# The last stage without GpSimd, its sample rows by column groups, its last tile in halves

### Which function is being tuned?

```python
def rmsnorm(x, g):
    xf = x.astype(jnp.float32)
    ms = jnp.mean(xf * xf, axis=-1, keepdims=True)
    return (xf * lax.rsqrt(ms + EPS)).astype(x.dtype) * g
...
    # hybrid_layer: three gated branches (z_a: RG-LRU, z_b: short conv, z_c: cross-attention)
    g = jax.nn.sigmoid(mg)
    g_a, g_b, g_c = jnp.split(g, N_BRANCH, axis=-1)
    y = (g_a * z_a + g_b * z_b + g_c * z_c) @ w_out
    return x + y, new_h, new_lru_buf, new_sc_buf
...
    y_prompt = rmsnorm(xp, final_norm_g)      # (8, 2048, 1024)
    y_sample = rmsnorm(xs, final_norm_g)      # (128, 1, 1024)
```

### Which lines change?

In the last stage the two small GpSimd operations of each tile are replaced by a logarithm and an exponential on ScalarE, with the factor 1/1024 moved into the square. The closing waits of SyncE are cut to the DMAs that store results (calls marked `True`; the calls for `o_lc`, `o_sc`, `o_pk`, `o_pv` and `o_T` are marked too). The sample rows come fourth instead of last; their 1,024 output columns are spread as four groups of 256 over four groups of 32 partitions (16 of the 32 rows are the last prompt rows again), so their sum of squares is gathered over the four groups by a matmul with a mask. Input and output of the sample rows get that layout on the host. The last prompt tile is worked in two halves of 512 columns with separate PSUM banks, and its scaling is shared by ScalarE and VectorE. The order "addition before the scaling of the tile ahead" is turned round for tiles up to 12.

```diff
@@ -66,6 +66,7 @@
         self.sems = {}
         self.streams = {}
         self.dma_cnt = {}
+        self.stored = {}
 
     def add_stream(self, key, sem):
         self.sems[key] = sem
@@ -134,11 +135,13 @@
             for out, in_ in pairs:
                 eng.dma_start(out=out, in_=in_).then_inc(sems[semkey], 16)
         st.ops.append(run)
+        if stores:
+            self.stored[semkey] = self.dma_cnt[semkey]
         self._done((semkey, self.dma_cnt[semkey]), reads, writes)
 
     def finish(self, block):
-        for k, v in self.dma_cnt.items():
-            if v and self.streams["sp"].seen.get(k, 0) < v:
+        for k, v in self.stored.items():
+            if self.streams["sp"].seen.get(k, 0) < v:
                 self.streams["sp"].ops.append(lambda e, k=k, v=v: e.wait_ge(self.sems[k], v))
         ss = self.streams
 
...
@@ -1187,39 +1193,129 @@
         m_xc = [Mem(f"xg{i}", m_gB.off + i * 4096, 1024, F32) for i in range(6)]
         m_yr = [Mem(f"yr{i}", m_uT.off + i * 4096, 1024, F32) for i in range(6)]
         m_fgb = Mem("fgb", m_uT.off + 6 * 4096, 1024, F32)
-        m_jk = Mem("jk", m_uT.off + 7 * 4096, 1024, F32)
+        m_jk = Mem("jk", m_uT.off + 7 * 4096, 512, F32)
+        m_fgs = Mem("fgs", m_uT.off + 7 * 4096 + 2048, 256, F32)
+        m_xs = Mem("xs4", m_gA.off, 256, F32)
+        m_ys = Mem("ys4", m_gA.off + 1024, 256, F32)
+        m_msk = Mem("msk", m_gA.off + 2048, 128, F32)
+        m_jk2 = Mem("jk2", m_gA.off + 4096, 1024, F32)
+        m_yl, m_yg = Mem("yl", m_gA.off + 8192, 1024, F32), Mem("yg", m_gA.off + 12288, 1024, F32)
         xaring, xgring, yrring = ring("xa", m_xa, True), ring("xg", m_xc, True), ring("yr", m_yr, True)
-        dsem("fgb")
-        fgb = m_fgb.ap
+        for k in ("fgb", "fgs", "xs4", "ys4"):
+            dsem(k)
+        fgb, msk, xs4, ys4 = m_fgb.ap, m_msk.ap, m_xs.ap, m_ys.ap
         G.dma("sp", [(fgb, final_norm_g.partition_broadcast(128))], 524288, [], [m_fgb.t], PF - 40, "fgb")
-        last = None
-        for ti in range(17):
-            nr = 128 if ti < 16 else TS
+        RS = 1.0 / math.sqrt(D)
+
+        def square(src, col, reads, prio):
+            n = src.shape[1]
+            G.act(lambda e: e.activation(out=m_jk.ap[:, 0:n], in_=src, func=AF.Square, scale=RS, accum_out=stat[:, col:col + 1]), n + 225,
+                  reads, [m_jk.t, t_st[col]], prio)
+
+        def power(col, prio, src=None, other=None):
+            st = stat[:, col:col + 1]
+            t_in = [t_st[col]] if src is None else [src.tok]
+            G.act(lambda e: e.activation(out=st, in_=st if src is None else src.ap[:, 0:1], func=AF.Ln,
+                                         bias=cst[:, 0:1] if other is None else stat[:, other:other + 1], scale=1.0), 1,
+                  t_in + ([m_cst.t] if other is None else [t_st[other]]), [t_st[col]], prio, LN)
+            G.act(lambda e: e.activation(out=st, in_=st, func=AF.Exp, scale=-0.5), 1, [t_st[col]], [t_st[col]], prio, LN)
+
+        def tile_in(ti, x_):
+            G.dma("sp", [(lambda: x_.ap, xp[ti * 128:(ti + 1) * 128, :])], 524288, [], [x_.tok], PF + min(ti, 16) * 3.5 - 80, None)
+
+        def tile_mm(ti, b, ap):
             c0 = ti * 128
-            P = PF + ti * 3.5
-            src, dst = (xp[c0:c0 + 128, :], y_p[c0:c0 + 128, :]) if ti < 16 else (xs[:, :], y_s[:, :])
+            return [lambda e, k=k: e.matmul(ap(), mT[:, k, c0:c0 + 128], wo[:, k, b * 512:(b + 1) * 512],
+                                            start=(k == 0), stop=(k == KC - 1)) for k in range(KC)]
+
+        def tile_reads(c0, c1):
+            return [t_mT[j][u] for j in range(8) for u in range(NU) if u * UW < c1 and c0 < (u + 1) * UW] + t_wo
+
+        def whole_tile(ti, P, last):
             x_, y_, ps = Handle(xaring if ti % 10 < 4 else xgring), Handle(yrring), Handle(PS)
             col = 20 + ti
-            G.dma("sp", [(lambda x_=x_, nr=nr: x_.ap[0:nr, :], src)], nr * 4096, [], [x_.tok], P - 80, None)
-
-            def mm(k, b, ps=ps, nr=nr, c0=c0):
-                return lambda e: e.matmul(ps.ap[0:nr, b * 512:(b + 1) * 512], mT[:, k, c0:c0 + nr], wo[:, k, b * 512:(b + 1) * 512],
-                                          start=(k == 0), stop=(k == KC - 1))
-            us = [u for u in range(NU) if u * UW < c0 + nr and c0 < (u + 1) * UW]
-            G.pe([mm(k, b) for b in range(2) for k in range(KC)], 3.46, [t_mT[j][u] for j in range(8) for u in us] + t_wo, [ps.tok], P)
-            res = G.dve(lambda e, ps=ps, y_=y_, x_=x_, nr=nr: e.scalar_tensor_tensor(
-                out=y_.ap[0:nr, :], in0=ps.ap[0:nr, :], scalar=0.5, in1=x_.ap[0:nr, :], op0=ALU.mult, op1=ALU.add), 1024,
-                [ps.tok, x_.tok], [y_.tok], P - 20)
+            tile_in(ti, x_)
+            G.pe([f for b in range(2) for f in tile_mm(ti, b, lambda b=b: ps.ap[:, b * 512:(b + 1) * 512])], 3.46,
+                 tile_reads(ti * 128, ti * 128 + 128), [ps.tok], P)
+            res = G.dve(lambda e: e.scalar_tensor_tensor(out=y_.ap, in0=ps.ap, scalar=0.5, in1=x_.ap, op0=ALU.mult, op1=ALU.add), 1024,
+                        [ps.tok, x_.tok], [y_.tok], P - 20)
+            if last is not None and ti < 13:
+                G.after(last, res)
+            G.act(lambda e: e.activation(out=m_jk2.ap, in_=y_.ap, func=AF.Square, scale=RS, accum_out=stat[:, col:col + 1]), 1024 + 225,
+                  [y_.tok], [m_jk2.t, t_st[col]], P)
+            power(col, P - 10)
+            parts = 2 if ti == 14 else 1
+            for b in range(parts):
+                h = slice(b * 1024 // parts, (b + 1) * 1024 // parts)
+                fin = G.dve(lambda e, h=h: e.scalar_tensor_tensor(
+                    out=y_.ap[:, h], in0=y_.ap[:, h], scalar=stat[:, col:col + 1], in1=fgb[:, h], op0=ALU.mult, op1=ALU.mult),
+                    1024 // parts, [y_.tok, t_st[col], m_fgb.t], [y_.tok], P + 5 * (parts - 1))
+            G.dma("sp", [(y_p[ti * 128:(ti + 1) * 128, :], lambda: y_.ap)], 524288, [y_.tok], [], P, None, True)
+            return fin
+
+        def sample_tile(P, last):
+            col = 36
+            for a in range(4):
+                G.dve(lambda e, a=a: e.tensor_copy(
+                    msk[32 * a:32 * a + 32, :].rearrange("p (b c) -> p b c", b=4),
+                    ident[32 * a:32 * a + 32, 32 * a:32 * a + 32].unsqueeze(1).to_broadcast([32, 4, 32])), 128,
+                    [m_ident.t], [m_msk.t], P - 60)
+            G.dma("sp", [(xs4, xs_q[:, :])], 131072, [], [m_xs.t], P - 50, "xs4")
+            G.dma("sp", [(m_fgs.ap[32 * g:32 * g + 32, :], final_norm_g[g * 256:(g + 1) * 256].partition_broadcast(32)) for g in range(4)],
+                  131072, [], [m_fgs.t], P - 50, "fgs")
+            ps, ps2 = Handle(PS, 1), Handle(PS, 1)
+            G.pe([lambda e, k=k, g=g: e.matmul(ps.ap[32 * g:32 * g + 32, 0:256], mT[:, k, TT - 32:TT], wo[:, k, g * 256:(g + 1) * 256],
+                                               start=(k == 0), stop=(k == KC - 1)) for k in range(KC) for g in range(4)], 1.1,
+                 tile_reads(TT - 32, TT), [ps.tok], P)
+            res = G.dve(lambda e: e.scalar_tensor_tensor(out=ys4, in0=ps.ap[:, 0:256], scalar=0.5, in1=xs4, op0=ALU.mult, op1=ALU.add), 256,
+                        [ps.tok, m_xs.t], [m_ys.t], P - 20)
             if last is not None:
                 G.after(last, res)
-            G.act(lambda e, y_=y_, nr=nr, col=col: e.activation(out=m_jk.ap[0:nr, :], in_=y_.ap[0:nr, :], func=AF.Square,
-                                                                accum_out=stat[0:nr, col:col + 1]), 1024 + 225,
-                  [y_.tok], [m_jk.t, t_st[col]], P)
-            rstd(col, nr, P)
-            last = G.dve(lambda e, y_=y_, nr=nr, col=col: e.scalar_tensor_tensor(
-                out=y_.ap[0:nr, :], in0=y_.ap[0:nr, :], scalar=stat[0:nr, col:col + 1], in1=fgb[0:nr, :], op0=ALU.mult, op1=ALU.mult), 1024,
-                [y_.tok, t_st[col], m_fgb.t], [y_.tok], P)
-            G.dma("sp", [(dst, lambda y_=y_, nr=nr: y_.ap[0:nr, :])], nr * 4096, [y_.tok], [], P, None)
+            square(ys4, col, [m_ys.t], P)
+            G.pe([lambda e: e.matmul(ps2.ap[:, 0:1], msk, stat[:, col:col + 1], start=True, stop=True)], 0.4,
+                 [m_msk.t, t_st[col]], [ps2.tok], P)
+            power(col, P, ps2)
+            fin = G.dve(lambda e: e.scalar_tensor_tensor(out=ys4, in0=ys4, scalar=stat[:, col:col + 1], in1=m_fgs.ap, op0=ALU.mult,
+                                                         op1=ALU.mult), 256, [m_ys.t, t_st[col], m_fgs.t], [m_ys.t], P)
+            G.dma("sp", [(y_s[:, :], ys4)], 131072, [m_ys.t], [], P, "ys4", True)
+            return fin
+
+        def last_tile(ti, P, last):
+            x_, yl, yg = Handle(xaring if ti % 10 < 4 else xgring), m_yl.ap, m_yg.ap
+            tile_in(ti, x_)
+            ty, tg_ = [m_yl.tok(f"yl{b}") for b in range(2)], [m_yg.tok(f"yg{b}") for b in range(2)]
+            for b in range(2):
+                ps = Handle(PS, 1)
```

(54 more changed lines are left out.)

### Where does the old version spend its time?

The page is one execution under the profiler, slowest core; times in us unless marked ns, Lnnn a source line. Parts: engine busy times, 40 slices in busy tenths (PEclk is TensorE's granted clock), DMA queues, the critical chain, the costliest instruction groups (busy, mean ns, idle before and its releaser), DMA issues.

```text
span 747.2 us, 12918 instructions; the slowest of 8 cores (745.6 to 747.2 us)
## 1 busy us (share of the span) xinstructions
PE 707.8 (95%) x4727; PEld 450.9 (60%) x4727; DVE 399.5 (53%) x382; ACT 335.8 (45%) x419; POOL 217.6 (29%) x302
## 2 busy tenths in 40 slices
PE   1899999999999999999999999999999999999992
PEld 1566666656566566566666666666666666664441
DVE  2445337947469469549694988533132222215664
ACT  3465478585796696894832112121212121122331
POOL 4554001002004002002041627262546343223221
PEclk9999999999999999999999999999999999999997
DMA  8994922123222112211142586832674725066642
GB/s 189 262 220 102 168 57 29 29 29 43 29 29 43 30 29 31 41 25 27 21 96 41 129 197 162 144 57 37 92 106 63 105 40 78 8 211 221 242 170 89
DMA packets 28927, 69.49 MB, mean 93 GB/s; under 512 B 3376, under 2 KB 7408, under 8 KB 28608
## 3 DMA queue, kind: packets, MB, share of 16 engines
q0 software_dynamic: 18000, 31.60, 29.1%
q1 hardware_dynamic: 10864, 37.06, 14.8%
HBM read 90.53 MB, written 9.82 MB: 134 GB/s over the span
## 4 chain that ended last, share of the span: by engine, by line
PE 91%; ACT 4%; DMA 2%; issue 1%; DVE 1%; POOL 0%; SPq 0%; POOLq 0%; ACTq 0%; DVEq 0%
PE PP L643 72%; PE PP L1206 8%; PE PP L686 6%; PE PP L987 2%; DMA R<-xp 2%; ACT R L839 1%; PE PP L733 1%; PE PP L917 1%; PE PP L979 1%; ACT R L721 0%; ACT R L843 0%; ACT R L880 0%; ACT L843 0%; DVE R L736 0%; PE PP L1103 0%
## 5 line engine op out<-in xcount | busy, mean ns | idle before, releaser
L643 PE MATMUL PP<-R 128*128 128x344 bf16 x3768 | 558.4, 309 | 6.0 <-ACT R L839 4.3
L643 PEld LDWEIGHTS PP<-R 128*128 128x128 bf16 x3768 | 366.3, 98 | 196.7 <-issue 16.3
L1158 ACT ACTIVATE R<-PP 128x688 f32<-128x688 f32 x72 | 53.6, 744 | 209.8 <-PE PP L643 197.6
L1167 DVE SCALAR_TENSOR_TENSOR R<-R,PP 128x688 f32<-128x688 f32 x72 | 62.2, 869 | 136.8 <-PE PP L643 128.8
L135 POOL DMA_DIRECT2D R<-w_in x68 | 37.8, 556 | 274.6 <-PE PP L643 240.1
L1206 PE MATMUL PP<-R 128*128 128x512 bf16 (+1 forms) x272 | 59.0, 379 | 0.0
L686 PE MATMUL PP<-R 128*128 128x344 bf16 x336 | 54.2, 319 | 3.8 <-DVE R L736 3.2
L1171 POOL TENSOR_TENSOR R<-R 128x688 f32<-128x688 f32 x24 | 41.1, 1721 | 41.8 <-DVE R L1167 35.0
L1176 POOL TENSOR_TENSOR R<-R 128x688 bf16<-128x688 f32 x24 | 40.8, 1720 | 18.6 <-DVE R L1167 18.2
L826 DVE SCALAR_TENSOR_TENSOR R<-R 128x2048 f32<-128x2048 f32 x18 | 42.3, 2350 | 7.2 <-ACT R L823 6.2
L1206 PEld LDWEIGHTS PP<-R 128*128 128x128 bf16 (+1 forms) x272 | 26.4, 97 | 32.2 <-issue 0.4
(11 more groups left out here) (119 smaller groups left out, 584.4 us busy)
## 6 DMA issues: line engine op xcount, KB each, us to landing
R<-w_in POOLq DMA_DIRECT2D x68, 256.0 KB, 4.0
R<-xp SPq DMA_DIRECT2D x32, 512.0 KB, 9.8
R<-ck SPq DMA_DIRECT2D x16, 512.0 KB, 4.5
y_p<-R SPq DMA_DIRECT2D x16, 512.0 KB, 2.8
R<-cv POOLq DMA_DIRECT2D x16, 256.0 KB, 6.9
R<-w_out POOLq DMA_DIRECT2D x8, 256.0 KB, 8.5
R<-xa_wo POOLq DMA_DIRECT2D x14, 128.0 KB, 4.8
R<-lru_wo POOLq DMA_DIRECT2D x8, 192.0 KB, 3.9
```

Of the source, the lines that this page charges most:

```text
L643: return lambda e: e.matmul(ps.ap[:, b * 512:b * 512 + BLK], lhs(k), rhs[:, k, c:c + BLK], start=(k == 0), stop=(k == nk - 1))
L1158: G.act(lambda e, ps=pg[u], th_=th_: e.activation(out=b3(th_.ap), in_=pv(ps), func=AF.Tanh, scale=0.5), UW, [pg[u].tok], [th_.tok], Px - E ...
L1167: G.dve(lambda e, zp=zp, th_=th_, dst=dst: e.scalar_tensor_tensor(out=b3(dst.ap), in0=b3(th_.ap), scalar=1.0, in1=pv(zp), op0=ALU.add, op1 ...
```

### How fast was the old version?

| | us |
|---|---|
| median of 3 runs | 749.75 (749.71 to 780.55) |
| profiled execution: span of the slowest core | 747.2 |
| spans of the eight cores | 745.6 to 747.2 |
| TensorE busy | 707.8 (95%) |
| VectorE / ScalarE / GpSimd busy | 399.5 / 335.8 / 217.6 |
| share of TensorE in the chain that ended last | 91% |

### What did the forecast say?

The prediction took TensorE to bound the last stage, with a serial tail of one tile behind it; savings of 2.4 + 1.9 + 0.6 + 3.9 = 8.8 us took 749.75 us to 740.9 us, range 739.2 to 743.8 us.

### Faster or slower?

Run time went down by 0.89%.

The changed kernel takes 742.71 us (median of 4 runs, 742.62 to 743.44) against 749.73 us before: a ratio of 0.9911 with a 95% interval of 0.9895 to 0.9927, that is 7.0 us less. It is a gain clear of noise and within 2%. The forecast was 740.9 us, with a range of 739.2 to 743.8.

The account below looks back on a forecast made before the run.

Parts of the forecast that it names:

- the tail of the last tile: Last matmul to the store: halving the last tile cuts 5.3 us to an estimated 3.4 us, 1.9 us less.
- GpSimd's closing drain: Program's end: with GpSimd's last work near 678 us its drain ends early and SyncE sets the end, 3.9 us less.
- The closing waits: Last store's issue to SyncE's drain, 3.6 us before: larger stores but fewer waits, 0.6 us less.
- The sample rows: TensorE's chain in the last stage: 0.9 us of matmuls plus 0.2 us mask matmul replace a full tile, about 2.4 us less.
- The danger that did not come: ScalarE, last stage: two table changes per tile make its work 4.3 us against TensorE's 3.46, giving back about 14 us: 754.5 us.

### Why was the prediction right?

The time, 742.71 us, lay in the range that was given, 739.2 to 743.8, and the four terms of the sum were the ones that the trace after shows. Together they were forecast at 8.8 us, and 7.06 us came. Every term came out smaller than forecast, the tail of the last tile by far the most.

**GpSimd's closing drain, forecast 3.9 us, measured 3.76. This is the main cause of the outcome.** In the kernel before, SyncE was through at 743.0 us and the end came at 747.2, because GpSimd's drain began with its last operation at 737.3 us and lasted 9.65 us, to 746.9. That this is cause and no coincidence was shown from both sides. With nothing but GpSimd's work in the last stage moved to ScalarE, the kernel before took 744.70 us against 748.95, a ratio of 0.9945 (0.9930 to 0.9960), and 4.06 us less from the first output matmul to the end. With one GpSimd operation of 0.50 us, which nothing waits for, put back at the end of the changed kernel, 4.17 of the 7.06 us were lost again.

**The closing waits.** The forecast, with fewer waits against a larger last store, was 0.6 us less between the last store's issue and SyncE's drain; 0.40 came. The last store, of 512 KB in place of 64, took 2.80 us to land in place of 1.91, and the waits behind the landing took 0.41 us in place of 1.71. What the edit is worth depends on who ends last. Alone in the kernel before, it brought SyncE forward by 1.6 us and the time not at all (1.0001, 0.9991 to 1.0011), since 5.75 us then passed from SyncE's drain to the end in place of 4.16. With all waits put back into the changed kernel the stage was 0.48 us longer.

**The sample rows, forecast 2.4 us, measured 2.32** on TensorE: 32 matmuls in 0.99 us and a mask matmul of 0.12 in the chain in place of a tile of 3.46. The estimate came from eight matmuls of 512 columns in four groups that took 0.61 us elsewhere in the kernel. In the sample rows' own matmuls four start within 10 ns of each other and the next four some 110 to 120 ns behind them. With the groups one behind the other the same 32 took 2.34 us. The Trainium skill, in "TensorE: Matmul & The Clock Gate", section "Part 3: Packing small matmuls — row/col tiling", says that matmuls on different tiles of the array overlap at about 4 ns of issue each; this trace agrees, with 3 to 4 ns.

**The tail of the last tile, forecast 1.9 us, measured 0.56. This is the step that was mis-sized.** The prediction took the halved last tile for the only work behind the last matmul and put its chain (addition, square, logarithm and exponential, scaling, hand-overs) at 3.4 us, up to the store. These are ScalarE's half scaling and the last three stores of the changed kernel, whose last matmul ends at 733.04 us:

```profile
735.67 0.72 ACT L1301 ACTIVATE R<-R 128x512 f32<-128x512 f32 x1
...
736.46 0.33 SPq L136 DMA_DIRECT2D y_p<-R  x1
...
736.88 0.39 SPq L136 DMA_DIRECT2D y_p<-R  x1
...
737.79 0.33 SPq L136 DMA_DIRECT2D y_p<-R  x1
```

One half of the last tile is stored 3.42 us behind the last matmul, so the chain itself was forecast well. Two things behind it were left out. The other half's store is issued 0.42 us later, at 3.84 us, although both scalings were over at 3.35 us. And a third store follows at 4.75 us: tile 14's two half scalings are placed behind all of the last tile's work on VectorE, start at 736.11 us and last 1.61 us, and the store that waits for them is the last one and carries 512 KB. With that scaling left out the last store was issued 3.84 us behind the last matmul in place of 4.75, SyncE's drain followed after 2.40 us in place of 3.22, and the time was 739.96 us, 1.71 us less in the stage. The priorities in the diff gave the place of that scaling away: `P + 5 * (parts - 1)` for tile 14 comes out above `P` of the last tile, whose P is 3.5 higher, and the operations with lower numbers go first. The list of VectorE's work behind the last matmul should have been added up; in the changed kernel it was 4.11 us.

**The danger that did not come.** If logarithm, exponential and square had needed two table loads of 1.28 us in each tile, ScalarE would have been slower than TensorE and some 14 us lost. The changed kernel has one load in the whole stage, at 682.8 us, on the first tile. The Trainium skill, in "ScalarE: Activation LUTs", section "Table sets: the hidden batching unit", has logarithm and exponential in one set; the trace agrees.

**What stays open.** How much the halving of the last tile brings by itself was not tried. Which part of the rest the new place of the sample rows or the turned order of addition and scaling has was not tried either. The 1.08 us by which the last stage began later in the profile after look like the scatter between profiles: in the four kernels made from the changed one, with the same instructions ahead of the stage, it began at 674.17 to 674.52 us, against 674.43 before. And why GpSimd's drain goes on for 9 us no run here shows.

### What carries over to other kernels?

Look at the program's end in the trace engine by engine, drains included, before anything in the tail is shortened: whichever drain ends last sets the time, and an edit to another engine's tail is worth nothing until then. Let GpSimd finish its last operation some 10 us ahead of the end (here it was 9.07 us of drain and 0.23 us more), even if its share of the work there is tiny. When a tile is split to shorten the tail, add up all work that each engine has behind the last matmul, that of the tile ahead included, and look at which store goes last.

### What did the hardware show that was not expected?

GpSimd's closing drain ended a fixed time behind its last operation: 9.07 to 9.08 us, on every core and in the profiles of all eight kernels. On the slowest cores it was 737.85 to 746.93 us before the change, 681.29 to 690.37 after it, 677.99 to 687.06 with only the root moved, and 734.87 to 743.94 with one operation at the end. The drain's recorded length, 9.6 or 10.7 us, differs because it is counted from that operation's start, and the operation took 0.5 or 1.6 us. VectorE's recorded drain in the same place is 1.28 us long before and 0.77 after.

A wait on a semaphore that has long been reached is not free for SyncE: 57 waits started between 739.8 and 742.9 us in the kernel before, mostly 0.05 us apart, and went on for 1.7 us after the last store of 64 KB had landed. With 7 waits SyncE was through 1.6 us sooner.

TensorE seems to start matmuls of another column group ahead of their turn. With eight matmuls of one group listed before eight of the next, the start times fall into four series of eight, each of which begins beside the fifth matmul of the one ahead, 452, 906 and 1359 ns behind the first. All 32 took 2.34 us, where one behind the other at 109 ns would have been an estimated 3.5.
